# The rows of the last two experts placed by one-hot products, the rest reloaded into the weight ring

**Trace summary.** One profiled execution on the slowest core, in us unless ns is written; L12 is line 12 of the kernel. 1 busy time (PEld: TensorE's weight loads), 2 busy tenths in 40 slices (PEclk: granted clock), 3 DMA queues, 4 the chain that ended last, 5 costly groups with the idle time before them and its releaser, 6 DMA issues.

```text
span 1280.6 us, 14802 instructions
## 1 busy us (share of the span) xinstructions
PE 1157.0 (90%) x5447; PEld 878.3 (69%) x5447; DVE 877.9 (69%) x1017; ACT 676.8 (53%) x860; POOL 193.4 (15%) x139
## 2 busy tenths in 40 slices
PE   6999999999899999999915999989979999999950
PEld 5789866645778888888703766445668888888840
DVE  5222154724698999889758676544488999989937
ACT  4321045610558887888635543240346887888831
POOL 3000000000202212221057000000111212222004
PEclk9999999999899999999956999999989999999985
DMA  9863330032369999999950254540537999999723
GB/s 275 254 206 132 132 132 1 1 116 99 131 233 363 377 384 385 383 387 376 350 180 34 68 157 111 158 172 34 197 134 278 373 371 389 384 384 383 290 100 129
DMA packets 66439, 289.49 MB, mean 226 GB/s; under 512 B 10748, under 2 KB 13484, under 8 KB 58019
## 3 DMA queue, kind: packets, MB, share of 16 engines
q1 hardware_dynamic: 45936, 239.22, 50.0%
q0 software_dynamic: 13824, 31.40, 7.2%
q10 hardware_dynamic: 6628, 18.20, 4.5%
HBM read 273.60 MB, written 28.02 MB: 236 GB/s over the span
## 4 chain that ended last, share of the span: by engine, by line
PE 84%; DVE 10%; ACT 2%; DMA 2%; issue 1%; ACTq 1%; SPq 0%; POOLq 0%; DVEq 0%
PE ps L635 79%; PE ps L858 2%; DVE ring_part L1603 2%; PE ps L743 2%; DVE arena L1551 1%; PE ps L879 1%; DVE x_tok L1766 1%; DVE ring_part L1744 1%; DMA arena<-in_x_dram 1%; DVE mv L1755 1%; PE ps L649 1%; DMA Y<-arena 1%; DVE x_tok L1769 1%; ACT ring L1294 0%; DVE xgT_lo L1596 0%
## 5 line engine op out<-in xcount | busy, mean ns | idle before, releaser
L1603 DVE TENSOR_TENSOR ring_part<-ring,x_hi 128x2048 fp32r<-128x2048 f32 x96 | 219.7, 2290 | 24.8 <-ACT x_hi L1049 23.7
L1603 DVE TENSOR_TENSOR ring_part<-ring,odd_hi 128x2048 fp32r<-128x2048 f32 x92 | 210.0, 2289 | 21.1 <-ACT odd_hi L1049 20.2
L1049 ACT ACTIVATE x_hi<-ring 128x2048 fp32r<-128x2048 f32 (+1 forms) x100 | 188.2, 1886 | 59.9 <-PE ps L635 56.7
L1049 ACT ACTIVATE odd_hi<-ring 128x2048 fp32r<-128x2048 f32 x92 | 176.5, 1920 | 50.2 <-PE ps L635 50.2
L635 PE MATMUL ps<-ring_part,xgT_hi 128*128 128x512 f32 x512 | 200.9, 392 | 0.0
L635 PE MATMUL ps<-x_hi,ring_part 128*128 128x512 f32 x544 | 151.9, 399 | 9.2 <-DVE ring_part L1744 6.1
L635 PEld LDWEIGHTS ps<-x_hi,ring_part 128*128 128x128 f32 x544 | 103.8, 192 | 34.5 <-issue 6.8
L635 PEld LDWEIGHTS ps<-ring_part,xgT_hi 128*128 128x128 f32 x512 | 97.4, 190 | 19.4
L635 PE MATMUL ps<-x_hi,xgT_hi 128*128 128x512 f32 x256 | 103.3, 404 | 5.6 <-DVE xgT_lo L1596 5.6
L635 PE MATMUL ps<-x_hi,xgT_lo 128*128 128x512 f32 x256 | 101.5, 396 | 0.0
L1921 POOL DMA_INDIRECT Y<-arena x32 | 32.3, 1009 | 453.2 <-ACT arena L1049 439.4
(11 more groups left out here) (219 smaller groups left out, 2062.9 us busy)
## 6 DMA issues: line engine op xcount, KB each, us to landing
ring<-in_w_gate_dram SPq DMA_DIRECT2D x32, 2048.0 KB, 11.7
ring<-in_w_up_dram SPq DMA_DIRECT2D x32, 2048.0 KB, 12.4
ring<-in_w_down_dram SPq DMA_DIRECT2D x32, 2048.0 KB, 12.6
ring<-in_w_pw_dram SPq DMA_DIRECT2D x6, 2048.0 KB, 14.2
ring<-in_w_in_attn_dram SPq DMA_DIRECT2D x5, 2048.0 KB, 10.5
arena<-Y ACTq DMA_DIRECT2D x16, 512.0 KB, 7.4
bias_rep<-bias_one ACTq DMA_DIRECT2D x1, 4608.0 KB, 17.8
arena<-arena SPq DMA_DIRECT2D x64, 66.0 KB, 2.1
```

The costliest lines, as they stand in the source:

```text
L1049: return act.activation(out_, in_, ACT.Copy)
L1603: tt(slot_part(base + p, 1)[:, 0, n], slot(base + p, 1)[:, 0, n], hi_half(p, h).bitcast(F32), ALU.subtract).then_inc(m["e_lo"], 1)
```

**Starting point.**

| | before |
|---|---|
| median of 3 runs, us | 1284.99 (1282.79 to 1285.89) |
| the profiled execution, us | 1282.49 |
| its span, us | 1280.6 |
| TensorE busy, us | 1157.0 (90%) |
| VectorE busy, us | 877.9 (69%) |
| ScalarE busy, us | 676.8 (53%) |
| GpSimd busy, us | 193.4 (15%) |
| chain of waits that ended last | TensorE 84%, VectorE 10%, ScalarE 2%, DMA 2% |
| rate of the DMA engines in full slices of the expert loops, GB/s | 371 to 389 |

**Reference program.**

```python
def moe(x, w_router, router_bias, w_gate, w_up, w_down):
    ...                                   # two of 16 experts a token, with weights that sum to 1
    gates = (jax.nn.one_hot(e_idx, N_EXPERTS, dtype=jnp.float32) * w[..., None]).sum(1).astype(x.dtype)
    y = jnp.zeros_like(xt)
    for e in range(N_EXPERTS):
        hid = jax.nn.silu(xt @ w_gate[e]) * (xt @ w_up[e])
        y = y + gates[:, e:e + 1] * (hid @ w_down[e])
    return y.reshape(b, s, d)

for layer in range(DEPTH):                # DEPTH = 2, SEQ = 512, D_MODEL = 1024, D_EXPERT = 512
    ...                                   # m: attention (layer 0) or convolution module (layer 1)
    x = layer_norm(ALPHA * x + m, ln_mix_g[layer], ln_mix_b[layer])
    f = moe(x, w_router, router_bias, w_gate[layer], w_up[layer], w_down[layer])
    x = layer_norm(ALPHA * x + f, ln_ffn_g[layer], ln_ffn_b[layer])
```

**Change tried.** The rows of experts 14 and 15 no longer go through memory. They are evicted already multiplied with their gates, as a high and a low part, and TensorE multiplies them with one-hot matrices of slots by tokens, which sum the rows of both experts at their tokens in PSUM. The rows of the other 14 experts are scattered as before, into a Y that SyncE has filled with zeros, and SyncE reloads them into two slots of the weight ring. VectorE adds those to the residual in `experts`, and in `moe_norm` only the PSUM sum. The gates are made during routing, the one-hot matrices before the expert loop and ahead of the last evictions.

```diff
+    LATE_BANKS = [(2, 3), (6, 7), (4, 5), (0, 1)]
 # SyncE, behind the first weights
+            for l in range(2):
+                sp.dma_start(Y[l].rearrange("(p r) (a n) -> p (r a) n", p=P, n=P),
+                             zeros[:, :].unsqueeze(1).broadcast_to([P, 64, P])).then_inc(S["y_zero"], 16)
 # SyncE, experts, behind the last weights of the layer, ahead of the convolution's
+                for par in range(2):
+                    m.wait(sp, f"s_done{par}", 16 * 7)
+                for k in range(2):
+                    load(sp, base + 48 + k, Y[l].rearrange("(k t p) n -> k p t n", k=2, t=NT)[k], NT)
 # TensorE, experts
                 gate_up(15)
+                m.wait(pe, "picks", 4)
+                for e in range(2):
+                    for t in range(NT):
+                        ins = mm(ps[7][:, 64 + e:65 + e], late_picks[:, t, e, :], t3(late_gate, 2)[:, t, e:e + 1],
+                                 t == 0, t == NT - 1)
+                ins.then_inc(m["idx_mm"], 1)
                 down(14)
 ...
 # TensorE, behind more_tiles
+            def late_rows(l):
+                m = L[l]
+                def part(n, t):
+                    for half, bank in enumerate(LATE_BANKS[t]):
+                        for p, y in enumerate((late_y_hi[n], late_y_lo[n])):
+                            ins = mm(ps[bank][:, :], late_tokens[n][:, t * P:(t + 1) * P], y[:, 512 * half:512 * (half + 1)],
+                                     n + p == 0, n + p == 2)
+                    if n == 1:
+                        ins.then_inc(m["y_mm"], 1)
+                m.wait(pe, "y_lo", 2)
+                m.wait(pe, "idx", 4)
+                for t in range(NT - 1):
+                    part(0, t)
+                m.wait(pe, "y_lo", 4)
+                for t in range(NT):
+                    if t == NT - 1:
+                        part(0, t)
+                    part(1, t)
 # ScalarE
+                def late_high(n):
+                    m.wait(act, "w_mm", 2 * down_at(14 + n) + 2)
+                    if n == 0:
+                        m.wait(act, "idx", 4)
+                    for half in range(2):
+                        act.activation(late_y_hi[n][:, 512 * half:512 * (half + 1)], ps[(5, 0)[n] + half][:, :], ACT.Copy,
+                                       scale=late_slot_gate[:, n:n + 1]).then_inc(m["y_cp"], 1)
                 hidden_high(15)
-                rows_out(14)
-                rows_out(15)
+                late_high(0)
+                late_high(1)
             def moe_norm(l):
-                m.wait(act, "y_all", 1)
-                for t in range(NT):
-                    for k in range(2):
-                        act.dma_start(yload[t][:, k, :], Y[l][k * SEQ + t * P:k * SEQ + (t + 1) * P, :])\
-                           .then_inc(m[f"y_in{t}"], 16)
                 if l == 0:
                     m.wait(act, "w_mm", 96)
                     for c in range(4):
                         filled(act, CONV + c)
+                    m.wait(act, "y_add", 8)
                     for c in range(2):
                         conv_weight_high(c)
 # VectorE, experts
+            def from_memory(l, k, t):
+                m, n = L[l], NT * k + t
+                m.wait(dve, "x_scaled", t + 1)
+                filled(dve, MOE[l] + 48 + k)
+                if n:
+                    m.wait(dve, "y_add", n)
+                stt(x_tok[:, t, :], slot(MOE[l] + 48 + k, NT)[:, t, :], g01[:, 4 * k + t:4 * k + t + 1], x_tok[:, t, :],
+                    ALU.mult, ALU.add).then_inc(m["y_add"], 1)
+            def late_low(l, n):
+                m = L[l]
+                for half in range(2):
+                    m.wait(dve, "y_cp", 28 + 2 * n + half + 1)
+                    cols = slice(512 * half, 512 * (half + 1))
+                    stt(late_y_lo[n][:, cols], ps[(5, 0)[n] + half][:, :], late_slot_gate[:, n:n + 1],
+                        late_y_hi[n][:, cols].bitcast(F32), ALU.mult, ALU.subtract).then_inc(m["y_lo"], 1)
                 rows_from_slots(l, 1)
+                rest_of_routing(l)
                 rows_low(0)
 ...
                 expert(1)
+                late_gates(l)
+                late_slots(l, 0)
                 with dve.Fori(0, ROUNDS) as i:
                     for e in (2, 3):
                         expert(e, i)
-                rest_of_routing(l)
                 expert(14)
 ...
-                for h in range(2):
-                    weight_low(down_at(15), h)
+                late_gate_of_slots(l)
+                weight_low(down_at(15), 0)
                 hidden_low(15)
+                weight_low(down_at(15), 1)
+                m.wait(dve, "hid", 16)
+                late_slots(l, 1)
+                late_low(l, 0)
+                for t in range(NT):
+                    from_memory(l, 0, t)
+                late_low(l, 1)
+                for t in range(NT):
+                    from_memory(l, 1, t)
 # VectorE, moe_norm
-                if l == 0:
-                    for c in range(2):
-                        conv_weight_low(c)
                 for t in range(NT):
                     row = x_tok[:, t, :]
-                    m.wait(dve, "x_scaled", t + 1)
-                    m.wait(dve, f"y_in{t}", 32)
-                    link(stt(row, yload[t][:, 0, :], g01[:, t:t + 1], row, ALU.mult, ALU.add))
+                    m.wait(dve, "y_mm", t + 1)
+                    for half, bank in enumerate(LATE_BANKS[t]):
+                        last = tt(row[:, 512 * half:512 * (half + 1)], ps[bank][:, :], row[:, 512 * half:512 * (half + 1)],
+                                  ALU.add)
+                    link(last)
                     if t >= 1:
                         scale_and_shift(t - 1)
-                    link(stt(row, yload[t][:, 1, :], g01[:, 4 + t:5 + t], row, ALU.mult, ALU.add))
                     moments(t, row, m, "ln2_ve")
 ...
                     for t in range(2):
                         conv_features_low(t)
+                    conv_weight_low(0)
 ...
             def conv():
+                conv_weight_low(1)
 # GpSimd
                 for e in range(NE):
-                    scatter(e)
+                    if e < 14:
+                        scatter(e)
 ...
-                m.wait(pool, "s_done0", 16 * 8)
-                m.wait(pool, "s_done1", 16 * 8)
-                pool.sem_inc(m["y_all"], 1)
+                m.wait(pool, "idx_mm", 4)
 ...
             L[0].wait(pool, "lnp2_in", 32)
+            pool.wait_ge(S["pw1_mm"], 2)
             link(pool.tensor_scalar(ln_b, ln_b, ALPHA, None, ALU.mult))
```

More of the change, by code:

```diff
@@ L226, in trunk @@
         over_picks = at(54, 512).bitcast(BF16).rearrange("p (a t n) -> p a t n", a=2, t=NT)
-        yload = [at(kib, 2 * D).rearrange("p (k n) -> p k n", k=2) for kib in (24, 32, 0, 8)]
+        late_y_hi = [one_pass_at("late_y_hi", arena_base + 24 * 1024, D), xgT_hi.rearrange("p k n -> p (k n)")]
+        late_y_lo = [one_pass_at("late_y_lo", arena_base + 28 * 1024, D), xgT_lo.rearrange("p k n -> p (k n)")]
+        late_tokens = [one_pass_at(f"late_tokens{n}", arena_base + kib * 1024, SEQ) for n, kib in enumerate((71, 50))]
+        late_picks = at(63, 2 * NT * P).rearrange("p (t e n) -> p t e n", t=NT, e=2)
         rsm = at(56, 16 * 256)
@@ L246, in trunk @@
         cvec = at(42, 64)
-        crow = at(43, 1024)
-        vrow = at(47, P)
+        crow = at(63, 1024)
         odd_taps = at(48, 512)
@@ L254, in trunk @@
         ident32 = sb("ident32", [P, 32])
+        zeros = sb("zeros", [P, P])
         mats = sb("mats", [P, 2, P])
@@ L290, in trunk @@
         NP = 12
-        MOE = [NP + 2, NP + 2 + 48 + 8]
-        CONV = NP + 2 + 48
+        MOE = [NP + 2, NP + 2 + 50 + 8]
+        CONV = NP + 2 + 50
         w_full = [sem(f"w_full{s}") for s in range(SLOTS)]
@@ L333, in trunk @@
         OWN = ("o_pick", "o_imm", "o_idx", "o_gath", "o_w", "o_mm", "o_tr", "o_silu", "o_cp", "o_scat", "o_chain",
-               "o_y", "p_chain")
+               "o_y", "o_yin", "o_yadd")
         class Layer:
@@ L475, in trunk @@
         ometa = small_buf(16, BF16)
+        late_row, late_gate, late_slot_gate = small_buf(2 * NT), small_buf(2 * NT), small_buf(2)
+        vrow = small_buf(P)
         assert off[0] <= 7 * 256, off[0]
@@ L497, in item_views, with over_rows @@
             return tiles_of({"q": qT, "k": kT, "vT": vgT}[kind][:, what, :], pair), in_tiles(bank, pair)
+        def over_rows(l):
+            a, b = (ring[:, (MOE[l] + p) % SLOTS, :] for p in (48, 49))
+            return dict(xg=a[:, 0:D], xgT=a[:, D:2 * D].rearrange("p (k n) -> p k n", k=KD), y=a[:, 2 * D:3 * D],
+                        hid=a[:, 3 * D:3 * D + DE], sig=a[:, 3 * D + DE:4 * D],
+                        hidT=b[:, 0:DE].rearrange("p (k n) -> p k n", k=KE),
+                        picks=b[:, DE:2 * DE].bitcast(BF16).rearrange("p (a t n) -> p a t n", a=2, t=NT),
+                        yload=[v.rearrange("p (t n) -> p t n", t=NT) for v in (a, b)])
```

(101 more changed lines are left out.)

42 lines of the change are left out of this document (22 added, 20 removed).

**Forecast.** Where the change acts, it took transfers and then VectorE, not TensorE or the weight stream, to set the time. 1285 - 4.5 (end) - 3 (first layer) + 1 (routing and gates) = 1278.5 us, range 1270 to 1287.

**After the run.** The kernel needs nearly the same time, 0.41% more.

| | before | changed |
|---|---|---|
| median of 9 runs, us | 1283.88 (1281.03 to 1289.61) | 1289.28 (1288.17 to 1292.37) |
| ratio to before, 95% interval | | 1.0041 (1.0023 to 1.0058) |
| the profiled execution, us | 1282.49 | 1289.91 |
| its span, us | 1280.6 | 1288.1 |

The change costs 0.4%, about 5 us, where 6.5 us of gain were forecast. The time is beyond the range of 1270 to 1287.

The account below looks back on a forecast made before the run.

Parts of the forecast that it names:

- the end of the kernel: Second layer's normalisation: starts no earlier, but one PSUM addition replaces two, 1.2 us a tile, 4 to 5 us gained.
- Passage and convolution together: First layer: 1.2 us a tile saved and VectorE starting earlier, against late convolution weights; 3 us of gain.
- the late weights: First layer: reload queued ahead of four convolution loads; last lands near 656, holding normalisation until about 662.
- the scaling: First layer: GpSimd's scaling moves into the convolution, which VectorE was said to set; no separate cost booked.
- The strongest way to slower: First layer: late convolution weights cost 6 us, GpSimd's moved work delays taps 5 us; about 1289; slower had chance 0.13.
- Routing and gate products: Ahead of the expert loop, now on VectorE: a cost of about 1 us.

**Why the prediction was wrong.**

**The main cause of the measured outcome.** The change gains 6.2 us at the end of the kernel, and spoils the way from the first layer into the convolution twice: in the passage (from the last down product of the first layer to VectorE's first channel block of the convolution) and in the eight channel blocks. First, the reload of the placed rows stands in SyncE's queue ahead of the convolution weights, and ScalarE waited for all four weight blocks before it split the first. With ScalarE asking only for the two blocks that it needs, the changed kernel went from 1289.28 to 1283.34 us. Second, GpSimd's eleven scaling operations were moved beside VectorE's first taps. With them back in their place alone it took 1284.38 us. With both edits it took 1276.49 us, a ratio of 0.9934 (0.9921 to 0.9947) to the kernel before, where the change as it stood has 1.0041 and either edit alone 0.9996 and 1.0002.

In the profiles the changed kernel lost 7.5 us where 6.5 of gain were forecast, a miss of 14. Passage and convolution together have 8.5 of it (5.5 lost, 3 of gain forecast), of which the two steps below, the late weights and the scaling, explain 3.3 and 3.7; the expert parts with the start of the kernel 7.3 (8.3 lost, 1 forecast), and the end gained 1.7 more than forecast.

**The end of the kernel, right.** Forecast: the scatter and reload leave the chain, but VectorE's inherited adds fill the time, so the normalisation starts no earlier, and 4 to 5 us come from one addition less in each tile. The start came 0.8 us earlier relative to the last down product (10.3 us for 11.1), and the normalisation took 28.8 us for 34.1. So 6.2 us and not 4.5, by the mechanism that was named.

**The late weights, seen and priced too low.** Forecast: the last block lands near 656 and holds the first root until 662, about 20 us after the last down product, where the kernel before has it 19.5 us after. Measured: the block landed at 666.4, and the first root came at 672.0, 23.3 us after the last down product. The sum let 12.6 MB flow at 385 GB/s from 623 on, 33 us. SyncE issued the first of it at 627.2, when the last scatter had landed, and it took 39.2 us. The last block could be issued only at 648.7, when the last down product freed its slot; but the DMA engines had no pause then (busy share 1.02 to 1.07 from 630 to 660), and what they moved was less in places than forecast, 295 GB/s from 640 to 645. Which of the late slot, the rate and the 4 MB ahead in the queue is most of the delay was not tried apart. With ScalarE's wait for the last two blocks gone, the passage was 8.6 us shorter.

**The scaling on GpSimd, the step that failed.** The prediction said that the scaling moves into the convolution, "which VectorE sets", and booked nothing for it: 3 us of gain for the whole first layer. It cost 11.8 us there, and the passage had only 8.1 us of gain for it: 3.7 us of loss by the trace, and 4.9 by the medians (1284.38 us with the scaling put back). The strongest way to slower in the prediction did name it, with 5 us. Its price could be read from the trace before: beside a GpSimd operation of 3.20 us an operation of VectorE on one column took 1.98. Eleven such operations in a row, against taps of 0.67 us, made each tap take about as long as one of them: seven took 19.63 us, 2.80 each, beside GpSimd operations of 2.67 to 3.27. The Trainium skill ("SBUF — State Buffer", SBUF: two separate sides) says that the port pair that VectorE and GpSimd share is an exclusive lock, held for the whole instruction; the trace agrees, since a tap of 0.67 us takes as long as one GpSimd operation and not some per cent longer.

The same move in the kernel before, alone, took 1284.84 us against 1284.14, no difference that can be told (1.0012, 0.9997 to 1.0028): 11.8 us lost in the convolution, 10.7 gained in the passage. So the move is not dear in itself. Part of the difference may be the hole that the late weights make, VectorE's wait of more than 8 us for the first root: with the scaling put back, GpSimd's first three operations end before the first root, where the wait for the weights covers what they cost VectorE. The passage pays 8.1 us for the scaling with that hole and 10.0 without it (55.5 us to 65.5, with ScalarE waiting for two blocks). But the convolution then lost 12.8 and not 11.8, and by the medians putting the scaling back was worth more without the hole (1283.34 to 1276.49 us) than with it (1289.28 to 1284.38). Why the same move is free in the kernel before and not in the changed one stays open in the main.

**Routing and gate products, mis-sized.** Forecast: 1 us in all. From the first scatter to the scatter of expert 12 each layer takes 0.6 us more (213.3 for 212.7), and from there to the last down product 2.0 us more (40.2 for 38.2), of which 1.84 are eight products with one column that stand between two large ones on TensorE's chain. That is 5.2 us in both layers. The prediction priced the gates on VectorE and nothing for these products on TensorE. Cutting them to two took 1.34 us out of their rows in each layer, but not out of the stretch, as the granted clock there was 0.72, so what they cost the kernel is not shown. Layer 1 as a whole lost only 1.9 us; the seven profiles differ by up to 4 us in its stretch from the last channel block to the first scatter (166.4 to 170.2), for reasons not looked into.

**The start, open.** By 67 us into the kernel the changed one was already 3.5 us late (GpSimd's load of the bias at 70.39 for 66.85). In the seven profiles this mark lies between 66.9 and 71.4, at 66.9 and 68.4 in the two kernels without the change and at 67.6 to 71.4 in the five with it. The two groups overlap, so most of it is spread, and the granted clock goes with it. From 40 to 50 us it was 1.00 in the four profiles with the mark at 66.9 to 68.4, and 0.83, 0.83 and 0.66 in those with 69.4, 70.4 and 71.4. Before, and changed:

```profile
40.00:50.00 10.00, 10.00 (x40) 6.15 (x39) 2.96 (x3) 5.80 (x9) 0.00 (x0) 1.00 0.61 213
```

```profile
40.00:50.00 10.00, 10.00 (x31) 5.19 (x30) 2.48 (x3) 4.62 (x7) 0.00 (x0) 0.83 0.61 213
```

The three with the lower clock all have the change, so that it belongs to the change is neither shown nor ruled out. From the mark to the first store of a tile's tokens for the gathers of layer 0 both kernels take the same time (215.6 and 215.5 us). SyncE issues the fill of the memory tensor with zeros within that stretch, from 113.9 us on, so it costs nothing on the path.

**What to carry to other kernels.**

When work moves from a path to the side, follow it to its new place and price it there: here back-to-back GpSimd operations beside a run of short VectorE operations made each of these take 2.80 us in place of 0.67. When a new transfer is put ahead of others in a queue, ask who waits for the last of those, and make each consumer wait only for the blocks that it reads; here that was worth 5.9 us, about as much as the change gains at the end of the kernel. A change that measured as a loss of 0.4% became a gain of 0.7% with two small edits, so the trace should be cut into stages before a change is thrown away.

**What the runs showed of the hardware.**

A chain of VectorE accumulations on 512 columns runs at 0.67 us each alone and at 2.80 beside back-to-back GpSimd operations, which themselves stretch from 2.34 us to 2.67 to 3.27. Operations of VectorE with one input in PSUM, of 0.64 us each, took no longer beside GpSimd: in the changed kernel's last norms two took 1.28 us at 1265.51, while a GpSimd operation ran from 1265.41 to 1267.75.
